# Projection of a hybrid encoder layer: x read in two layouts, the reciprocal root applied later

## What was changed

x is also given to the kernel with features on partitions (`x_turned`, laid out on the host), and each tile is loaded from there already turned. The plain rows are loaded as well, for the sum of squares alone. A turned tile is multiplied by gamma (tile 0 on VectorE in halves, the others on GpSimd) and split into high and low parts without its reciprocal root. The first and second units multiply these parts, and the reciprocal root of each token is applied as a scale while ScalarE copies their outputs out of PSUM. During the second unit the activations themselves are normalised: a diagonal of the reciprocal roots is multiplied by a matrix of ones on TensorE, which leaves them in every partition of PSUM; VectorE adds the two parts of a tile, multiplies by these rows, and the tile is split again. Units three and on use the normalised parts. The ten groups of transposes are gone, and x has buffers of its own, so the second unit's weights no longer wait for the last tile. The diff, added lines only, cut:

```diff
+        gamma = ph.sb("gamma", [P, KC])
+        ssq, root, rstd = ph.sb("ssq", [P, NT]), ph.sb("root", [P, NT]), ph.sb("rstd", [P, NT])
         raw = ph.sb("w_raw", [P, 2, KC, UW])
+        xt, rows = ph.sb("x_turned", [P, 2, KC, P]), ph.sb("rows", [P, 4 * (HEADS // 2) * HD])
+        xr = rows[:, 0:2 * D].rearrange("p (s d) -> p s d", s=2)
+        ones = ph.sb("ones", [P, P])
...
+        plain = lambda n: CR + n + 2
+        normal = lambda n: CR + NT + n + 2
+        gain = lambda k: gamma[:, k].unsqueeze(2).broadcast_to([P, k.stop - k.start, P])
+        def row_of(n):
+            return ps_c[:, 0, n // 4, n % 4 * P:n % 4 * P + P].unsqueeze(1).broadcast_to([P, KC, P])
...
+                def load_x(n):
+                    sp.dma_start(xt[:, n % 2].rearrange("p k t -> p (k t)"), x_turned[n]).then_inc(x_in[n % 2], 16)
+                def load_rows(n):
+                    sp.dma_start(xr[:, n % 2], x_d[:, n]).then_inc(rows_in[n % 2], 16)
                 def load_part(j):
                     sp.dma_start(raw[:, 0, parts[j]], w_d[:, parts[j], 0:UW]).then_inc(part_in[j], 16)
+                load_x(0)
                 ph.start(sp)
+                for j in range(4):
+                    load_part(j)
+                load_x(1)
                 sp.dma_start(ident_sb, ident).then_inc(ident_in, 16)
+                for n in range(2):
+                    load_rows(n)
+                for n in range(2, NT):
+                    sp.wait_ge(h_lo, plain(n - 2))
+                    load_x(n)
+                    sp.wait_ge(squared, CR + n - 1)
+                    load_rows(n)
+                    if n == 3:
+                        sp.dma_start(raw[:, 1], w_d[:, :, UW:2 * UW]).then_inc(w_in[1], 16)
...
+                pool.memset(ones[:], 1.0).then_inc(ones_set, 1)
+                pool.wait_ge(gamma_in, 16)
+                for n in range(1, NT):
+                    pool.wait_ge(x_in[n % 2], 16 * (n // 2) + 16)
+                    pool.tensor_tensor(xt[:, n % 2], xt[:, n % 2], gain(slice(0, KC)), ALU.mult).then_inc(x_ready, 1)
+                    if n == 3:
+                        pool.dma_start(rraw[:], w_d[:, :, (NA + NB) * UW:(NA + NB) * UW + RC]).then_inc(r_in, 16)
+                pool.wait_ge(h_lo, normal(NT - 1))
...
+                def square(n):
+                    act.wait_ge(rows_in[n % 2], 16 * (n // 2) + 16)
+                    act.activation(xr[:, n % 2], xr[:, n % 2], ACT.Square, accum_out=ssq[:, n:n + 1]).then_inc(squared, 1)
                     act.wait_ge(squared, CR + n + 1)
+                    act.activation(root[:, n:n + 1], ssq[:, n:n + 1], ACT.Sqrt, scale=1.0 / D,
                                    bias=cst["eps"]).then_inc(rooted, 1)
...
+                def x_hi(n, ready, at, k=slice(0, KC)):
+                    act.wait_ge(ready, CR + at)
+                    act.activation(act_hl.tile(0, n)[:, k], xt[:, n % 2, k], ACT.Copy).then_inc(h_hi, 1)
+                def scaled_out(n, t):
+                    act.wait_ge(inverted, CR + t + 1)
+                    evac(n * NT + t, t % 2, n * pair + t // 2, ps_t[:, t % 2], UW, rstd[:, t:t + 1])
                 def halves_hi(n):
                     act.wait_ge(w_in[n], 16)
+                    act.activation(whi[:, n], raw[:, n], ACT.Copy).then_inc(w_hi, 1)
...
+                def evac(q, s, use, src, width, scale=1.0):
                     act.wait_ge(p_full, CR + q + 1)
                     act.wait_ge(stored[s], ST + 16 * use)
+                    act.activation(stage[:, s, 0:width], src, ACT.Copy, scale=scale).then_inc(p_out, 1)
...
+                act.dma_start(gamma[:], norm_mix).then_inc(gamma_in, 16)
                 act.wait_ge(eps_set, CR + 3)
                 act.activation(root[:, 0:1], cst["one"], ACT.Sqrt)
+                x_hi(0, x_first, 1, halves[0])
                 first_hi(0)
+                x_hi(0, x_first, 2, halves[1])
+                for j in range(1, 4):
+                    first_hi(j)
+                x_hi(1, x_ready, 1)
+                for n in range(NT):
+                    square(n)
+                    scaled_out(0, n)
+                    act.wait_ge(p_out, CR + n + 1)
+                    act.dma_start(t_d[:, n, 0:UW], stage[:, n % 2]).then_inc(stored[n % 2], 16)
+                    if n + 2 < NT:
+                        x_hi(n + 2, x_ready, n + 2)
+                    if n == pair:
+                        halves_hi(1)
+                        load_w(2, 0)
                 hi(0, 16)
+                load_w(3, 1)
+                for t in range(NT):
+                    scaled_out(1, t)
+                    x_hi(t, rescaled, t + 1)
+                hi(1, 32)
+                load_w(4, 0)
+                evac_tok(2)
+                hi(0, 32)
+                with act.Fori(1, NB // 2) as i:
...
                     dve.memset(cst[c], value).then_inc(eps_set, 1)
                 dve.wait_ge(gamma_in, 16)
+                dve.wait_ge(x_in[0], 16)
+                for k in halves:
+                    dve.tensor_tensor(xt[:, 0, k], xt[:, 0, k], gain(k), ALU.mult).then_inc(x_first, 1)
+                def inverse(n):
                     dve.wait_ge(rooted, CR + n + 1)
+                    dve.reciprocal(rstd[:, n:n + 1], root[:, n:n + 1]).then_inc(inverted, 1)
...
+                def x_lo(n, hi_at, k=slice(0, KC)):
+                    dve.wait_ge(h_hi, hi_at)
+                    dve.tensor_tensor(act_hl.tile(1, n)[:, k], xt[:, n % 2, k], act_hl.tile(0, n)[:, k].bitcast(F32), ALU.subtract).then_inc(h_lo, 1)
+                def normalise(n):
+                    dve.wait_ge(p_full, CR + NT + n + 1)
+                    dve.tensor_tensor(xt[:, n % 2], act_hl.tile(0, n).bitcast(F32), act_hl.tile(1, n).bitcast(F32), ALU.add).then_inc(summed, 1)
+                    dve.wait_ge(summed, CR + n + 1)
+                    dve.tensor_tensor(xt[:, n % 2], xt[:, n % 2], row_of(n), ALU.mult).then_inc(rescaled, 1)
+                    x_lo(n, normal(n))
+                x_lo(0, CR + 1, halves[0])
                 first_lo(0)
+                x_lo(0, CR + 2, halves[1])
+                for j in range(1, 4):
+                    first_lo(j)
+                x_lo(1, plain(1))
+                for n in range(NT):
+                    inverse(n)
+                    if n + 2 < NT:
+                        x_lo(n + 2, plain(n + 2))
+                    if n == pair:
+                        lo(1, 1)
+                dve.wait_ge(inverted, CR + NT)
+                dve.wait_ge(ident_in, 16)
+                dve.tensor_tensor(diag, ident_sb.unsqueeze(1).broadcast_to([P, NT, P]), rstd[:].unsqueeze(2).broadcast_to([P, NT, P]), ALU.mult
+                                  ).then_inc(spread, 1)
+                lo(0, 2)
+                dve.wait_ge(rows_full, CR + 1)
+                for n in range(NT):
+                    normalise(n)
+                lo(1, 3)
+                with dve.Fori(2, (NB + NA) // 2) as i:
...
+                def before_k(k):
+                    if k % 2 == 0:
+                        pe.wait_ge(part_lo if k < 6 else w_lo, CR + (k // 2 + 1 if k < 6 else 1))
+                    if k % (KC // 2) == 0:
+                        pe.wait_ge(h_lo, CR + k // (KC // 2) + 1)
+                product(0, 0, 0, 0, before_k)
+                for t in range(1, NT):
+                    pe.wait_ge(h_lo, plain(t))
+                    product(0, 0, t, t % 2)
+                pe.wait_ge(w_lo, CR + 2)
+                for t in range(NT):
+                    product(1, 1, t, t % 2)
+                    if t == 0:
+                        pe.wait_ge(ones_set, CR + 1)
+                        pe.wait_ge(spread, CR + 1)
+                        for c, (a, b) in enumerate(TOK3):
+                            mm = pe.matmul(ps_c[:, 0, c, 0:b - a], ones[:], diag[:, a // P:b // P], start=True, stop=True)
+                        mm.then_inc(rows_full, 1)
+                pe.wait_ge(w_lo, CR + 3)
+                for t in range(NT):
+                    pe.wait_ge(h_lo, normal(t))
+                    product(2, 0, t, t % 2)
...
+        "x_turned": np.concatenate([given["x_sample"][0], given["x_prompt"][0]]).reshape(NT, P, KC, P).transpose(0, 3, 2, 1).reshape(NT, P, D),
+    arrays["norm_mix"] = given["norm_mix"].reshape(KC, P).T
```

More of the change, by code:

```diff
@@ L153, in pairs, with project @@
     return t.rearrange("... (d e) -> ... d e", e=2)[..., e]
-def project(nc, x, w_cols, norm_mix, qk_norms, cos, sin, cst, ident, ident_in, act_hl, proj_t, proj_c, codes, ss, gates, w_gk, gates_in):
+def project(nc, x, x_turned, w_cols, norm_mix, qk_norms, cos, sin, cst, ident, ident_in, act_hl, proj_t, proj_c, codes, ss, gates, w_gk, gates_in):
     with ExitStack() as ctx:
@@ L162, in project @@
         RC, STACK = 2 * RANK, P // (2 * RANK)
-        gamma = ph.sb("gamma", [P, D])
-        ssq, root, rstd = ph.sb("ssq", [P, 2]), ph.sb("root", [P, 2]), ph.sb("rstd", [P, 2])
+        gamma = ph.sb("gamma", [P, KC])
```

(138 more changed lines are left out.)

## What the kernel has to compute

```python
def _rmsnorm(x, g):
    xf = x.astype(jnp.float32)
    y = xf * lax.rsqrt(jnp.mean(xf * xf, axis=-1, keepdims=True) + EPS) * g.astype(jnp.float32)
    return y.astype(x.dtype)

def _layer(x, norm_mix, w_in, ...):
    h = _rmsnorm(x, norm_mix)
    proj = h @ w_in
    gq, gk, gv, gg, r_f, r_b, aq, ak, av, z_a, z_b = jnp.split(proj, _split_points(), axis=-1)
    o_a = _gla_branch(...)      # gated linear attention, two directions
    o_b = _gqa_branch(...)      # grouped-query attention
    merged = jax.nn.sigmoid(z_a) * (o_a @ w_o_gla) + jax.nn.sigmoid(z_b) * (o_b @ w_o_att)
    x = x + merged @ w_out
    x = x + _expert_choice_ffn(_rmsnorm(x, norm_ffn), ...)      # 16 experts
    return x
```

## The kernel as it stood

| what | before |
|---|---|
| time, median of 3 | 3083.82 us |
| span of the profiled execution | 3083.4 us |
| TensorE busy | 2978.4 us (97%) |
| VectorE, ScalarE, GpSimd busy | 56%, 48%, 20% |
| chain that ended last, TensorE's part at the four main lines | L2415 34%, L2426 11% (experts), L2405 and L2393 1% |
| TensorE busy in 0 to 10, 10 to 20, 20 to 40 us | 0.35, 7.63, 18.32 us |
| TensorE busy in 40 to 480 us | 439.9 us of 440 |
| GpSimd's last store in the projection | 508.98 us |

### Profiler output for the unedited kernel

One profiled execution on the slowest core, in us unless ns is written; L12 is line 12 of the kernel. 1 busy time (PEld: TensorE's weight loads), 2 busy tenths in 40 slices (PEclk: granted clock), 3 DMA queues, 4 the chain that ended last, 5 costly groups with the idle time before them and its releaser, 6 DMA issues. The chain is left out here.

```text
span 3083.4 us, 51568 instructions
## 1 busy us (share of the span) xinstructions
PE 2978.4 (97%) x19368; PEld 2383.8 (77%) x19368; DVE 1729.7 (56%) x1824; ACT 1488.4 (48%) x1652; POOL 630.1 (20%) x732
## 2 busy tenths in 40 slices
PE   8999999999989999989979999999999999999998
PEld 6788888778877799877857777777777777777776
DVE  4100100555544499944486767677676767676765
ACT  4211111556643366633635555656565656555564
POOL 0038885022211000011110111111111101111100
PEclk9999999999999999999989999999999999999999
DMA  5323422433335200055539787778787777878772
GB/s 173 119 93 118 145 84 81 137 123 103 109 103 198 76 21 14 14 196 195 174 134 378 279 312 278 289 277 317 280 307 286 286 271 298 300 278 312 278 289 96
DMA packets 197672, 602.88 MB, mean 196 GB/s; under 512 B 14272, under 2 KB 46016, under 8 KB 197584
## 3 DMA queue, kind: packets, MB, share of 16 engines
q1 hardware_dynamic: 167408, 512.60, 44.9%
q0 software_dynamic: 21312, 71.25, 7.8%
q10 hardware_dynamic: 8864, 17.83, 1.7%
HBM read 525.34 MB, written 76.28 MB: 195 GB/s over the span
## 5 line engine op out<-in xcount | busy, mean ns | idle before, releaser
L2309 DVE TENSOR_TENSOR ex_w_lo<-ex_w_raw,ex_w_hi 128x2048 fp32r<-128x2048 f32 x384 | 875.4, 2291 | 332.1 <-ACT ex_w_hi L2252 326.2
L2252 ACT ACTIVATE ex_w_hi<-ex_w_raw 128x2048 fp32r<-128x2048 f32 x381 | 725.6, 1917 | 369.7 <-PE ex_ps_s L2415 368.5
L2415 PE MATMUL ex_ps_s<-ex_w_hi,ex_xS 128*128 128x512 f32 x2048 | 565.6, 393 | 1.1 <-issue 1.1
L2415 PEld LDWEIGHTS ex_ps_s<-ex_w_hi,ex_xS 128*128 128x128 f32 x2048 | 380.5, 188 | 84.4 <-issue 8.0
L2415 PE MATMUL ex_ps_s<-ex_w_lo,ex_xS 128*128 128x512 f32 x1024 | 316.9, 391 | 0.0
L2415 PE MATMUL ex_ps_s<-ex_w_hi,ex_hidS 128*128 128x512 f32 x1024 | 290.1, 395 | 0.0
L2426 PE MATMUL ex_ps_p<-ex_w_raw,ex_xP 128*32 128x256 f32 x4096 | 227.6, 380 | 0.0
L2415 PEld LDWEIGHTS ex_ps_s<-ex_w_lo,ex_xS 128*128 128x128 f32 x1024 | 192.8, 188 | 40.9
L2234 POOL DMA_INDIRECT y<-ex_ye_p,ex_rows_y x16 | 47.5, 2967 | 854.7 <-DVE ex_ye_p L2346 854.7
L2415 PEld LDWEIGHTS ex_ps_s<-ex_w_hi,ex_hidS 128*128 128x128 f32 x1024 | 187.7, 188 | 36.9
L475 DVE TENSOR_TENSOR pj_w_lo<-pj_w_raw,pj_w_hi 128x4096 fp32r<-128x4096 f32 x7 | 31.9, 4554 | 313.1 <-ACT pj_w_hi L384 313.1
(11 more groups left out here) (426 smaller groups left out, 5577.4 us busy)
## 6 DMA issues: line engine op xcount, KB each, us to landing
ex_w_raw<-w_e_gate SPq DMA_DIRECT2D x128, 1024.0 KB, 5.6
ex_w_raw<-w_e_up SPq DMA_DIRECT2D x128, 1024.0 KB, 10.2
ex_w_raw<-w_e_down SPq DMA_DIRECT2D x128, 1024.0 KB, 8.9
proj_t<-pj_stage SPq DMA_DIRECT2D x60, 256.0 KB, 2.0
pj_w_raw<-w_cols ACTq DMA_DIRECT2D x7, 2048.0 KB, 9.5
z_w_raw<-w_z SPq DMA_DIRECT2D x16, 512.0 KB, 3.6
gate_logits<-gl_z_stage SPq DMA_DIRECT2D x32, 256.0 KB, 2.1
pj_w_raw<-x SPq DMA_DIRECT2D x10, 512.0 KB, 3.7
```

The costliest lines, as they stand in the source:

```text
L2252: act.activation(whl[0][:, j % NHL], raw[:, j % NRAW], ACT.Copy).then_inc(w_hi, 1)
L2309: dve.tensor_tensor(whl[1][:, j % NHL], raw[:, j % NRAW], whl[0][:, j % NHL].bitcast(F32), ALU.subtract).then_inc(w_lo, 1)
L2415: mm = pe.matmul(ps_s[:, s, c:c + 512], x(part, k), whl[w][:, j % NHL, kk, c:c + 512], start=k == 0 and part + w == 0, stop=k == 2 * PU - ...
```

## A guess before measuring

TensorE was taken to bound the projection, never idle after its first microseconds. Won 8 + 3 and about 1.5 us more, lost 3 + 1.3: near 8 us, giving 3075.8 us, range 3071.5 to 3081.0.

## On the chip

The kernel needs nearly the same time, 0.15% more.

The kernel after takes 3088.11 us against 3083.6 for the one before, medians of 20 runs each: a ratio of 1.0015 (95% interval 1.0009 to 1.0021). It is 4.5 us slower, and the forecast was 3075.8.

What follows compares the result with a forecast made beforehand.

Steps and rivals of the forecast that it cites:

- A group of transposes costs 0.88 us, nine of them 8 us; the products begin at 10.2 us and not 13.96.: First unit on TensorE: nine removed transpose groups among products win about 8 us, the earlier start 3 us.
- About 1 us of wait for the second tile, about 3 at the ninth.: First unit: TensorE waits about 1 us for GpSimd's second tile, about 3 us while the second unit's weights are split.
- The second unit's weights come early, worth 1.5 us.: Start of the second unit: its weights come late in the kernel before; ending that wins about 1.5 us more.
- A wait costs its own length.: First unit: the waits, about 1 us at tile two and 3 at tile nine, were priced without any slower clock.
- Spreading the reciprocal roots costs TensorE 1.3 us.: Spreading the reciprocal roots on TensorE loses about 1.3 us, estimated from the transposes' rate over 1,280 columns.
- Normalising stays hidden behind the products.: Normalising takes VectorE and ScalarE about 5.2 us a tile, just under a product's 5.60 us, so it should stay hidden.
- The strongest way to a slower kernel: GpSimd slows VectorE, normalising falls behind, TensorE waits about 1.5 us a tile in two units: 3092 us; slower given 0.06.
- What the first units win reaches the end whole.: All later blocks follow TensorE, so what the first three units win is taken to reach the end whole.

## Looking back

### Why the prediction was wrong

The prediction was that taking out the transposes and starting earlier would win some 12 us, that a few microseconds of new waits would be paid, and that the kernel would get 8 us faster. It got 4.5 us slower.

**The main cause** is the feeding of the first unit, which gave back most of the gain: TensorE waited 7.75 us for tiles of x and then ran 3.4 us' worth slower, at a granted clock down to 0.50 (1.2 GHz of 2.4). With the second unit's weights loaded in four pieces and split two tiles later, the kernel took 3082.44 us beside 3083.23 for the one before, where the change stood 4.5 us over it; that step of 5.3 us is clear of noise. A second cost, some 1 to 2 us, came from where the change happened to put the weights in memory. With these put back at a multiple of 512 bytes as well, the kernel took 3079.97 us beside 3082.71, 2.7 us less, of which the interval (0.9983 to 1.0001) leaves open whether it is a gain at all.

- *A group of transposes costs 0.88 us, nine of them 8 us; the products begin at 10.2 us and not 13.96.* Right: they began at 9.39. Outputs of the first unit with no wait or lower clock between them lay 5.62 us apart (73.46 and 79.08), where the kernel before had 6.48, and in spite of all waits the unit ended at 79.08 us and not 81.58.
- *About 1 us of wait for the second tile, about 3 at the ninth.* Right in size: 0.89 and 2.56 us. GpSimd took 2.62 us for the second tile and not 2.0. The wait at the ninth is VectorE splitting the second unit's weights, from 57.94 for 4.42 us, ahead of a reciprocal.
- *The second unit's weights come early, worth 1.5 us.* This is the step that failed. In the kernel before, the late weights cost 0.45 us and not 1.5: the second unit's first output left 6.05 us behind the first unit's last, where a product takes 5.60. And the prediction put the price of the earlier load at nothing, without a look at what is issued behind it. The 2 MB were issued at 21.90 us and the fifth tile at 22.39; the tile reached GpSimd at 34.81, and TensorE waited 4.30 us for it. The Trainium skill, "DMA: Bandwidth & Descriptors", section "Two DMAs through the same engine are not ordered", says that within one queue of one DMA engine descriptors start in order. The trace agrees: the weights landed first, at 33.0 us, and the tile at 34.7, 12.3 us after its issue, where the quickest tile took 3.7. With the weights in four pieces and the same bytes the wait for this tile was 0.16 us, so the sum of the bytes was not it. Order within a queue is not the whole of it either: in the kernel with pieces and the later split, the tenth tile took 8.7 us to land behind 2 MB that another queue carried.
- *A wait costs its own length.* Left out: the two waits of 4.30 and 2.56 us were followed by a granted clock of 0.50 to 0.86 for 4 to 6 us each. With the weights in pieces and split later, two waits of 1.7 us were followed by 1.00.
- *Spreading the reciprocal roots costs TensorE 1.3 us.* Mis-sized: two outputs lie 7.77 us apart there, where a product takes 5.62, so it cost about 2.2 us. The estimate took the transposes' rate, 1.04 us for 1,024 columns; these matmuls took 1.96 us for 1,280, from 84.45 us to the next product at 86.41.
- *Normalising stays hidden behind the products.* Right: VectorE sat idle 0.79 us ahead of most tiles' first pass, and the products kept 5.62 us. The strongest way to a slower kernel that the prediction named, GpSimd slowing VectorE until normalising falls behind, did not happen. GpSimd did slow VectorE in the first unit: one split of a tile took 2.53 us and not 1.23 in the change, and with the weights moved back and nothing else changed, two such splits of 2.89 and 2.92 us stood in waits of 2.63 and 4.29 us.
- *What the first units win reaches the end whole.* Two costs that the change itself brought were left out. First, the rate. The lead was 2.9 us at the second unit's first output (84.70 against 87.63); the spreading took 2.2 of it, and 59 products of 5.623 us and not 5.600 took 1.4, so that at 418 us the kernel was 0.6 us behind. The split weights began 128 bytes past a multiple of 512 bytes; moving them back gave 5.600, and moving those of the kernel before by 128 bytes gave 5.623 and a time 2.0 us higher, which alone is not clear of noise. Second, the attention took 2.6 us longer, of which 1.7 lie in one VectorE scaling that ran 2.08 us and not 0.35 because GpSimd multiplied at the same time. The Trainium skill, "SBUF — State Buffer", section "Who interferes with whom", says that VectorE in a mode which a scaling can enter contends with GpSimd for a pair of ports, that whoever issues first holds it for the whole instruction, and that the other is blocked. The trace agrees on the blocking: the scaling ended 0.15 us after GpSimd's 1.89 us did. On who is first it does not, as far as recorded starts tell: the scaling that waited had started 0.04 us earlier. With GpSimd delayed by 0.4 us the scaling took 0.35 us and the attention 3 us less. A lead as such was kept: with pieces, later split and weights moved back, the profiled execution was 5.9 us ahead at 418 us and 6.2 at the end.

What stays open: why 50 ns of order in the attention fell one way in every kernel made from the change that left GpSimd in the attention as it was, and the other way in the kernel before and its shifted copy. Stages after the projection also differ by 1 to 3 us either way between single executions, and these were not followed; the kernel with the pieces, the later split and the weights moved back lies 6.2 us under the one before in its profiled execution and 2.7 in the medians. How much of the fifth tile's delay comes from its place in the queue, and how much from 2 MB moving at the same time, no run separates.

### What to carry to other kernels

When a load moves earlier, look at what is issued behind it, on the same queue and on others, and price a wait of TensorE with the slower clock that can follow it (it did after 2.56 us and more here, and not after 1.7). When buffers are added or change size, note where the operands of the main matmuls come to lie: an unchanged loop can become some tenths of a per cent slower. A forecast that carries a gain through 2,500 us of later stages needs room for both.

### What was not expected of the hardware

- A float32r matmul of 512 columns was 0.4% slower (5.623 against 5.600 us for 24 of them) when its split weights began 128 bytes past a multiple of 512 bytes in each partition. Only these two places were tried, and other tensors moved along with the weights.
- A scaling of 128x256 that takes VectorE 0.35 us took 2.08 us where GpSimd's multiplication, which reads and writes other tensors, was recorded as starting 0.04 us after it, and 0.35 us where it started 0.09 us after; there GpSimd took 2.02 us and not 1.89.
